# First loads as unbroken blocks, constants behind them on one queue, and another order of calls, in a hybrid attention block on eight cores

## The chip, the cores and the metric

The kernel runs on all 8 cores of one Trainium2 chip. Each core computes 128 of the 1024 tokens; nothing is exchanged between cores, and each core reads what it needs of the whole sequence itself. The metric is the time on the device of the slowest core, in microseconds. A core has the engines TensorE (PE), VectorE (DVE), ScalarE (ACT), GpSimd (POOL) and SyncE (SP), each of which works through its own list of instructions in order, and 16 DMA engines. Instructions of different engines are ordered by semaphores.

## The reference

One layer of a streaming encoder, all in float32:

```
h = RMSNorm(x);  z = h @ W_in            # [q | k | v][c_q | c_kv | k_rope][gate_A | gate_B]
y_A = sliding-window attention: 8 heads of 64, 2 key heads, window 128 in chunks of 64, ALiBi, learned sinks, QK-norm
y_B = latent attention: q from c_q (256), k and v from c_kv (128), 8 heads, 64 + 32 rotary, causal by chunks, QK-norm
m = sigmoid(gate_A) * (y_A @ W_branch_A) + sigmoid(gate_B) * (y_B @ W_branch_B)
x = x + m @ W_out
x = x + relu(RMSNorm(x) @ W_ff1)^2 @ W_ff2
```

## The kernel before

**Units.** The weights come in 106 units of mostly 128 x 1024 numbers (512 KB): 0 to 7 are the columns for q, k, v and c_q (`qkc_unit`), 8 and 9 those from c_q to the queries (`uq_unit`), 10 to 25 the gates (`gate_unit`), 26 to 33 the branches (`branch_unit`), 34 to 41 the output (`out_unit`), 42 to 105 the two layers of the FF. A unit is loaded into a slot by SP (`unit_load`, L484), rounded to a high part by ACT (`split_hi`, L680), and the remainder is taken by DVE (`split_lo`, L1392). PE (`unit`, L1031) multiplies three times: high by high, low by high, high by low. There are four buffers for the high part, so `split_hi(u)` waits until PE is through unit u - 4. A load waits until the unit before it in its slot has been used.

**Token tiles.** The latent attention needs keys and values of all 8 tiles of 128 tokens, n = 0 to 7, the core's own first. For tile n, `x_load` (L496) brings x transposed and `x_nat_load` (L503) brings it by token; `z_tile` (L1059) multiplies x with the 160 columns of c_kv and k_rope in plain float32; ACT copies that (`z_read`) and sums its squares (`z_squares`), and squares x (`x_square`); `ckv_transpose`, `ckvT_high` and `ckvT_low` turn c_kv around and split it; `kv_tile` (L1081) makes keys and values. The scales of tile n are computed on POOL (`token_scales`, L628, and `key_scales`, L646), in a chain of short operations. DVE reads the values times that scale (`v_read`), sums the squares of the keys (`key_sum`), scales and rotates the keys (`key_scale`, `rotate_key`, `key_rope`), and `key_transpose` (L1097) and `kT_read` store them transposed. POOL's list begins with the angles of the rotation (`angles`, L577), which need the positions and `small`, ACT takes their sines (`sines`), and `rope_tables` follows.

**The start.** `w_first` holds the 8 blocks of 160 columns for `z_tile`, the second four blocks in front of the first four, and behind them 23 columns of gains (`cols`). `first_load(i)` (L508) loads half i of it, and half i of x tile 0, as slices of larger tensors. `small` (the sinks, the gains of the rotation, the frequencies and the identity that PE transposes with) and the positions are loaded from ACT's queue (L745, L746). PE multiplies zeros (`warm`) until the first half is there. DVE multiplies each half with the gain (`wckv_scale`).

**The order.** The order on each engine is written out at the end of its block, with loops over the tiles. Between the tiles stand the gate units, two per tile, the steps of the sliding-window attention (`qa_transpose`, `ka_transpose`, `scores_a`, `exp_a`, `probs_a_transpose`, `values_a`), and `gate_bias`. Then the latent attention runs over 8 heads: `scores_b(h + 2)` between `probs_b_transpose(h)` and `values_b(h)`; ACT's `exp_b(h + 1)` and `pT_read(h)`, DVE's `row_max`, `k_low` and `pT_read`. Heads 3 to 7 use split keys. `gate_sigmoid` on ACT follows the last `exp_b`. After it come the branches, the output and the FF.

Of the kernel before, what the change touches and what calls it, by code (L numbers as in the profile page):

```python
# [26 lines left out]
P = 128  # L27
# [33 lines left out]
G_MIX, G_MLP, G_CQ, G_CKV, G_QA, G_KA, G_QB, G_KB, N_COLS = 0, 8, 16, 18, 19, 20, 21, 22, 23  # L61
R_SINK, R_GQ, R_GK, R_FREQ, N_ROWS = 0, 8, 40, 72, 88
# [38 lines left out]
def build(nc, t):  # L101
    with ExitStack() as ctx:
# [131 lines left out]
        w_first = place("w_first", [P, KD * CR + N_COLS])  # L234
# [248 lines left out]
        def _(sp):  # L483
# [24 lines left out]
            def first_load(i):  # L508
                k = slice(4 * i, 4 * i + 4)
                w = slice(0, 4 * CR) if i else slice(4 * CR, KD * CR + N_COLS)  # L510
                sp.dma_start(w_first[:, w], t["w_first"][:, w]).then_inc(wckv_landed[i], 16)
                sp.dma_start(xT[0][:, k, :], t["x_all"][0, :, k, :]).then_inc(x0_landed[i], 16)
# [22 lines left out]

            first_load(0)
            first_load(1)
            x_load(1)
            x_load(2)
            for u in range(U_QKC, U_UQ):  # L540
                unit_load(u)
                if u == 3:
                    key_positions_load()
            wkv_load()
            x_nat_load(0)
            unit_load(8)
            unit_load(9)
            x_nat_load(1)
            unit_load(10)
            unit_load(11)  # L550
            mask_loads()
            for n in range(3, T):
                x_load(n)
                unit_load(2 * n + 6)
                x_nat_load(n - 1)
                unit_load(2 * n + 7)
                if n == 5:
                    bias_load()
            x_nat_load(T - 1)
            for u in range(2 * T + 6, N_UNITS):  # L560
                if u == U_A + LATE_SLOTS:
                    own_load()
                unit_load(u)
            for i in range(len(OUT_PARTS)):
                store(i)
# [3 lines left out]
        def _(pool):  # L569
# [91 lines left out]

            angles()
# [4 lines left out]
            for n in range(T - 1):  # L667
                key_scales(n + 1)
                if n == 1:
                    halo_token_scales()  # L670
                elif n == 3:
                    query_scales()
                if n + 2 < T:
                    token_scales(n + 2)
                if n == 0:
                    own_token_scales()

        @block.scalar
        def _(act):
# [64 lines left out]
            def act_first():  # L744
                act.dma_start(pos_i[:, :], t["pos_cols"]).then_inc(pos_in, 16)  # L745
                act.dma_start(small[:, :], t["small"]).then_inc(small_in, 16)  # L746
                act.wait_ge(warm_ready, 1)
                link(act, act_step, act.activation(junk[0:1, P:CR], junk[0:1, 0:CR - P], ACT.Sin))
# [167 lines left out]

            act_first()
# [11 lines left out]
            z_squares(2)  # L929
            split_hi(2)  # L930
            split_hi(3)
            ckvT_high(1)
            split_hi(4)
            split_hi(5)
            sines()
            split_hi(6)
# [3 lines left out]
            split_hi(8)  # L940
            cq_read()
            kva_read()
            cqT_high()
            split_hi(9)
            k_square(0)
# [3 lines left out]
            x_square(1)  # L949
            for n in range(T):  # L950
                first_split, *other_splits = splits(n)
                if n:
                    split_hi(first_split)
                if n + 1 < T:
                    k_square(n + 1)
                if n + 2 < T:
                    ckvT_high(n + 2)
                if n == 0:
                    split_hi(first_split)
                if n in (4, 6):  # L960
                    exp_a(n // 2 - 2)
                    kT_read(n)
# [943 lines left out]
```

## Time and profile before

| | |
|---|---|
| median of 3 runs | 263.6 us (263.59 to 265.17) |
| the profiled execution | 264.24 us, span of its slowest core (core 1) 262.4 us |
| spans of the 8 cores | 260.6, 262.4, 261.0, 260.5, 260.0, 261.8, 259.9, 261.0 us |
| busy share of the span | PE 95%, DVE 81%, ACT 76%, POOL 28% |
| DMA | 67.53 MB, mean 257 GB/s |
| chain that ended last | PE 73%, DVE 10%, POOL 6%, no known wait 4%, DMA 3%, ACT 2% |

The profile shows the slowest core. A busy engine is one with an instruction running; PE's matmuls are pipelined and their ends modelled, so the weight loads (PEld) are listed beside them. A wait is put down to the releaser that came last. Times are from the start of the span. A plain float32 matmul has two records, so a `z_tile` of 8 has 16.

### The profile page before, as it was taken

To read this page: it belongs to the slowest core of one execution; us is meant where nothing else is said; L and a number is where in the kernel's file an instruction comes from. 1 tells how busy PE (TensorE), PEld (TensorE's weight loads), DVE (VectorE), ACT (ScalarE), POOL (GpSimd) and SP (SyncE) were. 2 spreads that over 40 slices of the span, in tenths; PEclk is the share of its full clock that TensorE was granted. 3 is DMA by queue.
4 is the path that set the end of the run, shared out by engine and by line. 5 is a ranking of instruction groups with operands and counts; after the bars stand their busy time and mean duration, and the time that the engine had idled before them with its cause. 6 is when DMAs were issued, how large, how long until landed. Compare 5 with 4: busy or idle time off the path is not lost.

```text
span 262.4 us, 3760 instructions; the slowest of 8 cores (259.9 to 262.4 us)
## 1 busy us (share of the span) xinstructions
PE 248.9 (95%) x1300; PEld 205.5 (78%) x1300; DVE 213.5 (81%) x286; ACT 199.9 (76%) x291; POOL 74.7 (28%) x116
## 2 busy tenths in 40 slices
PE   5699999799999999999999989999999999999995
PEld 5698877487889878499998768787888888888883
DVE  1349795978998699987876998996989898988882
ACT  2269685899889886967765667889999989777760
POOL 1789958598888462000000000000000000000000
PEclk9689999999999999999999999999999999999999
DMA  6999999999859884697034899999999999999002
GB/s 140 296 336 335 316 310 343 289 297 335 305 164 277 303 245 146 167 282 272 2 93 150 236 283 290 317 340 339 340 340 327 313 310 342 329 337 338 24 1 80
DMA packets 19491, 67.53 MB, mean 257 GB/s; under 512 B 2440, under 2 KB 2954, under 8 KB 19342
## 3 DMA queue, kind: packets, MB, share of 16 engines
q1 hardware_dynamic: 19024, 67.18, 79.9%
q10 hardware_dynamic: 448, 0.12, 0.3%
q8 instruction: 10, 0.16, 0.2%
q14 instruction: 9, 0.07, 0.1%
HBM read 66.76 MB, written 0.52 MB: 256 GB/s over the span
## 4 chain that ended last, share of the span: by engine, by line
PE 73%; DVE 10%; POOL 6%; issue 4%; DMA 3%; ACT 2%; SPq 0%; DVEq 0%; POOLq 0%; ACTq 0%
PE PS L1042 48%; PE PS L1051 7%; PE PS L1242 5%; PE PS L1071 4%; PE PS L1226 4%; DMA w_first<-in_w_first 3%; DVE w_lo L1405 2%; POOL k_scale L572 2%; PE PS L1094 2%; DVE w_lo L1407 2%; ACT w_hi L692 1%; PE PS L1175 1%; POOL qk_scale L572 1%; PE PS L1173 1%; DVE k_ss L1514 1%
## 5 line engine op out<-in xcount | busy, mean ns | idle before, releaser
L1407 DVE SCALAR_TENSOR_TENSOR w_lo<-raw,w_first,w_hi 128x1024 fp32r<-128x1024 f32 (+1 forms) x57 | 70.8, 1276 | 8.7 <-ACT w_hi L692 8.5
L692 ACT ACTIVATE w_hi<-raw,w_first 128x1024 fp32r<-128x1024 f32 (+2 forms) x58 | 63.8, 1130 | 7.8 <-DMA raw<-in_wg 3.6
L1405 DVE TENSOR_TENSOR w_lo<-raw,w_hi 128x1024 fp32r<-128x1024 f32 x48 | 57.7, 1222 | 5.9 <-ACT w_hi L692 5.9
L692 ACT ACTIVATE w_hi<-raw 128x1024 fp32r<-128x1024 f32 x48 | 50.1, 1058 | 11.3 <-PE PS L1042 11.1
L1071 PE MATMUL PS<-w_first,xT 128*128 128x160 f32 x128 | 21.5, 328 | 3.8 <-DMA xT<-in_x_all 2.5
L1071 PEld LDWEIGHTS PS<-w_first,xT 128*128 128x128 f32 x128 | 20.3, 213 | 4.3 <-issue 2.8
L1042 PE MATMUL PS<-w_hi,x2T_hi 128*128 128x512 f32 x64 | 20.6, 403 | 0.0
L1042 PE MATMUL PS<-w_lo,x2T_hi 128*128 128x512 f32 x64 | 20.2, 397 | 0.1
L1042 PE MATMUL PS<-w_hi,uT_hi 128*128 128x512 f32 x64 | 20.3, 397 | 0.0
L1042 PE MATMUL PS<-w_lo,uT_hi 128*128 128x512 f32 x64 | 20.1, 395 | 0.0
L1042 PE MATMUL PS<-w_hi,uT_lo 128*128 128x512 f32 x64 | 20.0, 394 | 0.0
L1042 PE MATMUL PS<-w_hi,x2T_lo 128*128 128x512 f32 x64 | 20.0, 393 | 0.0
L1042 PE MATMUL PS<-w_hi,hT_hi 128*128 128x512 f32 (+1 forms) x56 | 17.4, 404 | 0.0
L1042 PE MATMUL PS<-w_lo,hT_hi 128*128 128x512 f32 (+1 forms) x56 | 16.5, 385 | 0.8 <-DVE w_lo L1407 0.6
L1242 PEld LDWEIGHTS PS<-v_nat,pT 128*128 128x128 f32 x128 | 15.5, 192 | 1.3 <-ACT pT L871 0.7
L1042 PE MATMUL PS<-w_hi,hT_lo 128*128 128x512 f32 (+1 forms) x56 | 15.9, 377 | 0.0
L1242 PE MATMUL PS<-v_nat,pT 128*128 128x64 f32 x128 | 15.3, 272 | 0.0
L1042 PEld LDWEIGHTS PS<-w_lo,x2T_hi 128*128 128x128 f32 x64 | 11.9, 188 | 3.4 <-DVE w_lo L1407 0.6
L1042 PEld LDWEIGHTS PS<-w_lo,uT_hi 128*128 128x128 f32 x64 | 12.0, 188 | 3.0
L1042 PEld LDWEIGHTS PS<-w_hi,x2T_lo 128*128 128x128 f32 x64 | 12.0, 188 | 3.0
L1042 PEld LDWEIGHTS PS<-w_hi,uT_lo 128*128 128x128 f32 x64 | 12.0, 188 | 2.9
L864 ACT ACTIVATE probs<-PS,b_bias,qb_scale 128x1024 f32<-128x1024 f32 x8 | 9.7, 1208 | 6.1 <-DVE b_bias L1604 5.8
(244 smaller groups left out, 504.3 us busy)
## 6 DMA issues: line engine op xcount, KB each, us to landing
raw<-in_w SPq DMA_DIRECT2D x64, 512.0 KB, 8.1
raw<-in_wg SPq DMA_DIRECT2D x16, 512.0 KB, 12.8
raw<-in_wq SPq DMA_DIRECT2D x8, 512.0 KB, 14.0
x_nat<-in_x_tokens SPq DMA_DIRECT2D x8, 512.0 KB, 11.8
raw<-in_wo SPq DMA_DIRECT2D x8, 512.0 KB, 10.0
xT<-in_x_all SPq DMA_DIRECT2D x7, 512.0 KB, 14.3
raw<-in_wa SPq DMA_DIRECT2D x4, 512.0 KB, 10.7
raw<-in_wb SPq DMA_DIRECT2D x4, 512.0 KB, 4.4
```

What stands on the lines that cost most here:

```text
L572: return pool.tensor_tensor(out, in_, minus_half[0:in_.shape[0], 0:in_.shape[1]], ALU.pow)
L692: act.activation(w_hi[u % HI_RING][:, start:w], raw[s][:, start:w], ACT.Copy, scale=1.0 if g is None else g).then_inc(hi_done, 1)
L864: act.activation(probs[h % 2][:, :], pair(s_pair(h)), ACT.Exp, bias=b_bias[:, h:h + 1], scale=qb_scale[:, h:h + 1], accum_out=b_sum[:, h:h ...
L1042: ins = pe.matmul(out, sides[low_side], w[:, c], start=first and n == 0, stop=last and n == 2)
L1051: ins = pe.transpose(out_of(i), tile, ident[0:k, 0:k])
L1071: ins = pe.matmul(PS[:, z_bank(n), 0:CR], xT[n % 3][:, k, :], w_ckv[k], start=k == 0, stop=k == KD - 1)
L1094: ins = pe.matmul(out, a, w[:, c], start=i == 0, stop=i == 2)
L1173: pe.matmul(out, pt_own[:, g, :], kva_own[:, 1, n, :], start=g == 0, stop=False, skip_group_check=True)
L1226: ins = pe.matmul(out, q, k[:, c], start=i == 0, stop=i == len(products) - 1)
L1242: ins = pe.matmul(PS[:, 6, h * V_DIM:(h + 1) * V_DIM], pT[h % 2][:, k, :], v_nat[:, k, h * V_DIM:(h + 1) * V_DIM], start=k == 0, stop=k == ...
L1405: dve.tensor_tensor(w_lo[s][:, 0:w], raw[s][:, 0:w], hi, ALU.subtract).then_inc(unit_ready, 1)
L1407: dve.scalar_tensor_tensor(out=w_lo[s][:, 0:w], in0=raw[s][:, 0:w], scalar=g, in1=hi, op0=ALU.mult, op1=ALU.subtract).then_inc(unit_ready, 1)
```

## The change

1. `w_first` is given as two tensors that are each contiguous, `w_first` (the first four blocks and the gains, padded from 23 to 64 columns) and `w_second`; the two halves of x tile 0 come from a tensor `x_first` in which each half is contiguous.
2. The loads of `small` and the positions move from ACT's list to SP's, behind x tile 1.
3. The order of the calls is written out call by call on every engine. On POOL it is the order of before. On SP, PE, ACT and DVE it differs up to the end of the attention; after it only a few transposes and splits change places by a unit or a few.
4. `branch_unit(26)` stands ahead of the probabilities of head 0 and therefore waits for `yAT_ready`.

```diff
-                w = slice(0, 4 * CR) if i else slice(4 * CR, KD * CR + N_COLS)
-                sp.dma_start(w_first[:, w], t["w_first"][:, w]).then_inc(wckv_landed[i], 16)
-                sp.dma_start(xT[0][:, k, :], t["x_all"][0, :, k, :]).then_inc(x0_landed[i], 16)
+                w = slice(0, 4 * CR) if i else slice(4 * CR, KD * CR + N_COLS_PADDED)
+                sp.dma_start(w_first[:, w], t[("w_first", "w_second")[i]]).then_inc(wckv_landed[i], 16)
+                sp.dma_start(xT[0][:, k, :], t["x_first"][i]).then_inc(x0_landed[i], 16)
+
+            def small_loads():
+                sp.dma_start(small[:, :], t["small"]).then_inc(small_in, 16)
+                sp.dma_start(pos_i[:, :], t["pos_cols"]).then_inc(pos_in, 16)
...
             def act_first():
-                act.dma_start(pos_i[:, :], t["pos_cols"]).then_inc(pos_in, 16)
-                act.dma_start(small[:, :], t["small"]).then_inc(small_in, 16)
...
-                if u == U_B:
+                if u == U_A:
+                    pe.wait_ge(yAT_ready, 1)
+                elif u == U_B:
                     pe.wait_ge(yBT_ready, 1)
...
+        "w_second": ckv[:, KD // 2:].reshape(P, -1),
+        "w_first": np.concatenate([ckv[:, 0:KD // 2].reshape(P, -1),
...
+        m["x_first"] = x_columns[tiles[0]].reshape(P, 2, KD // 2, P).transpose(1, 0, 2, 3)
```

The new orders, with several calls to a line. SP, to unit 24 (the rest as before):

```
first_load(0) first_load(1) x_load(1) small_loads x_load(2) unit_load(0..7) wkv_load x_nat_load(0) unit_load(8)
x_load(3) key_positions_load unit_load(9) x_nat_load(1) x_load(4) unit_load(10..12) x_nat_load(2) x_load(5) unit_load(13..15)
x_nat_load(3) unit_load(16,17) x_nat_load(4) x_load(6) unit_load(18) bias_load mask_loads unit_load(19) x_nat_load(5)
unit_load(20) x_load(7) unit_load(21..23) x_nat_load(6) x_nat_load(7) unit_load(24) ...
```

PE, from the last `qkc_unit` to the yB transposes:

```
ckv_transpose(2) cq_transpose kv_tile(0) z_tile(3) kv_tile(1) uq_unit(0) uq_unit(1) z_tile(4) ckv_transpose(3) key_transpose(0)
kv_tile(2) gate_unit(0) gate_unit(1) z_tile(5) key_transpose(1) gate_unit(2) kv_tile(3) gate_unit(3..5) key_transpose(2)
gate_unit(6) ckv_transpose(4) qa_transpose ckv_transpose(5) gate_unit(7) ka_transpose kv_tile(4) key_transpose(3) z_tile(6)
qb_transpose gate_unit(8) scores_a(0) kv_tile(5) gate_unit(9) ckv_transpose(6) key_transpose(4) z_tile(7) probs_a_transpose(0)
gate_unit(10) kv_tile(6) values_a(0) gate_unit(11) ckv_transpose(7) key_transpose(5) gate_unit(12) scores_a(1) first_scores
kv_tile(7) gate_unit(13) key_transpose(6) gate_unit(14) probs_a_transpose(1) gate_unit(15) values_a(1) key_transpose(7)
yA_transpose scores_b(0) scores_b(1) branch_unit(26) probs_b_transpose(0) scores_b(2) values_b(0) probs_b_transpose(1)
scores_b(3) scores_b(4) probs_b_transpose(2) values_b(1) values_b(2) probs_b_transpose(3) scores_b(5) scores_b(6)
probs_b_transpose(4) values_b(3) values_b(4) probs_b_transpose(5) scores_b(7) branch_unit(27) probs_b_transpose(6) values_b(5)
probs_b_transpose(7) values_b(6) values_b(7) branch_unit(28) yB_transpose
```

ACT, from `split_hi(6)` to the branches:

```
split_hi(6) z_squares(2) ckvT_high(1) sines split_hi(7) wkv_high x_square(0) cq_read kva_read cqT_high split_hi(8) k_square(0)
split_hi(9) x_square(1) k_square(1) ckvT_high(2) z_read(3) z_squares(3) split_hi(10) qb_read split_hi(11) ckvT_high(3)
z_squares(4) split_hi(12) kT_read(0) x_square(2) halo_scales k_square(2) query_squares split_hi(13) split_hi(14) kT_read(1)
split_hi(15) k_square(3) x_square(3) z_read(4) split_hi(16) z_squares(5) split_hi(17) kT_read(2) ckvT_high(4) z_read(5)
qaT_read x_square(4) kaT_read split_hi(18) k_square(4) ckvT_high(5) kT_read(3) window_values exp_table qT_read split_hi(19)
x_square(5) z_read(6) z_squares(6) split_hi(20) exp_a(0) kT_read(4) k_square(5) ckvT_high(6) split_hi(21) pt_own_read(0)
split_hi(22) split_hi(23) x_square(6) z_read(7) z_squares(7) k_square(6) ckvT_high(7) kT_read(5) split_hi(24) x_square(7)
split_hi(25) q_high exp_a(1) k_square(7) kT_read(6) split_hi(26) pt_own_read(1) split_hi(27) split_hi(28) kT_read(7) yAT_high
exp_b(0) k_high(3) exp_b(1) pT_read(0) k_high(4) exp_b(2) pT_read(1) k_high(5) exp_b(3) pT_read(2) k_high(6) exp_b(4) pT_read(3)
split_hi(29) k_high(7) split_hi(30) exp_b(5) pT_read(4) exp_b(6) pT_read(5) gate_sigmoid exp_b(7) pT_read(6) pT_read(7)
```

DVE, to the end of the sliding-window attention:

```
clear wckv_scale(0) hT_low(0) wckv_scale(1) hT_low(1) halo_low ckvT_low(0) split_lo(0..6) ckvT_low(1) split_lo(7) wkv_low q_read
cqT_low window_squares split_lo(8) v_read(0) key_sum(0) key_distance split_lo(9) rotate_key(0) ckvT_low(2) key_scale(0)
key_rope(0) key_sum(1) score_gains v_read(1) split_lo(10) split_lo(11) split_lo(12) own_sums ckvT_low(3) rotate_key(1)
key_scale(1) key_rope(1) key_sum(2) v_read(2) split_lo(13) split_lo(14) rotate_key(2) split_lo(15) query_sums key_scale(2)
key_rope(2) key_sum(3) split_lo(16) scale_own split_lo(17) ckvT_low(4) v_read(3) rotate_key(3) rotate_query key_scale(3)
key_rope(3) split_lo(18) key_sum(4) ckvT_low(5) gate_bias(0) v_read(4) rotate_key(4) key_scale(4) key_rope(4) split_lo(19)
scores_a_bias(0) split_lo(20) v_read(5) key_sum(5) ckvT_low(6) rotate_key(5) split_lo(21) pt_halo_read(0) key_scale(5)
key_rope(5) yA_read(0) split_lo(22) key_sum(6) ckvT_low(7) v_read(6) rotate_key(6) split_lo(23) scores_a_bias(1) key_scale(6)
key_rope(6) split_lo(24) first_row_max key_sum(7) split_lo(25) rotate_key(7) pt_halo_read(1) v_read(7) key_scale(7) key_rope(7)
split_lo(26) yA_read(1) gate_bias(1) row_max(0) yAT_low row_max(1) q_low pT_read(0) ...
```

## Rows read from the trace of the kernel before

**Rows 1.** Stretches: start:end and length, busy time of engines, granted clock, DMA share, GB/s.
```profile
5.00:10.00 5.00, 1.32 (x8) 1.11 (x8) 1.03 (x3) 0.83 (x2) 2.45 (x5) 0.86 0.87 257
10.00:15.00 5.00, 4.99 (x19) 4.99 (x20) 2.25 (x3) 1.69 (x7) 4.41 (x8) 0.50 0.99 320
...
33.15:68.20 35.05, 31.94 (x173) 25.82 (x174) 28.41 (x60) 29.01 (x59) 26.67 (x38) 1.00 1.00 317
68.20:108.50 40.30, 39.98 (x232) 32.78 (x230) 36.30 (x74) 34.25 (x68) 23.83 (x39) 1.00 0.69 217
```

**Rows 2.** Timeline of 0 to 22 us: start, us, engine, line, operation, [idle before, releaser].
```profile
7.50 0.43 POOL L587 TENSOR_TENSOR ang<-pos_c,small 128x144 f32<-128x144 f32 x1 [2.29 <-DMA small<-in_small]
...
9.13 0.82 DVE L1421 TENSOR_TENSOR w_first<-w_first 128x640 f32<-128x640 f32 x1 [3.97 <-DMA w_first<-in_w_first]
...
10.01 6.18 PE L1071 MATMUL PS<-w_first,xT 128*128 128x160 f32 x24 [1.34 <-DVE w_first L1421]
...
16.14 2.34 PE L1071 MATMUL PS<-w_first,xT 128*128 128x160 f32 x16
```

**Rows 3.** Loads of the first 3 us: KB, us from issue to landing.
```profile
xT<-in_x_all SPq DMA_DIRECT2D x1, 512.0 KB, 8.5
...
small<-in_small ACTq DMA_DIRECT2D x1, 108.0 KB, 6.2
```

**Rows 4.** Timeline of PE from 33 us.
```profile
33.58 0.44 PE L1051 MATMUL PS<-small,cq_nat 128*128 128x128 f32 x2 [0.47 <-ACT cq_nat L771]
```

**Rows 5.** Waits of PE's weight loads, 33 to 68 us: in total, times, longest.
```profile
PEld PS L1051 <- issue: 1.8, 3, 0.6
PEld PS L1051 <- ACT z_c L708: 1.7, 1, 1.7
PEld PS L1042 <- DVE w_lo L1407: 1.4, 2, 1.0
```

**Rows 6.** Timeline of ACT, 42 to 66 us.
```profile
44.46 1.15 ACT L692 ACTIVATE w_hi<-raw,w_first 128x1024 fp32r<-128x1024 f32 x1 [2.24 <-DMA raw<-in_wg]
...
46.97 1.15 ACT L692 ACTIVATE w_hi<-raw,w_first 128x1024 fp32r<-128x1024 f32 x1 [1.37 <-DMA raw<-in_wg]
```

**Rows 7.** Timeline of 22 to 42 us: scale of the first tile, and its use.
```profile
33.02 0.73 POOL L572 TENSOR_TENSOR cx_scale<-cx_ms,minus_half 128x2 f32<-128x2 f32 x1
...
36.24 0.75 DVE L1519 TENSOR_SCALAR v_nat<-PS,cx_scale 128x512 f32<-128x512 f32 x1
```

**Rows 8.** Page part 5: the splits on DVE and ACT, busy us and mean ns of one.
```profile
L1407 DVE SCALAR_TENSOR_TENSOR w_lo<-raw,w_first,w_hi 128x1024 fp32r<-128x1024 f32 (+1 forms) x57 | 70.8, 1276 | 8.7 <-ACT w_hi L692 8.5
L692 ACT ACTIVATE w_hi<-raw,w_first 128x1024 fp32r<-128x1024 f32 (+2 forms) x58 | 63.8, 1130 | 7.8 <-DMA raw<-in_wg 3.6
```

**Rows 9.** Timeline of PE, 103 to 152 us: transposes of head 0.
```profile
109.15 1.09 PE L1051 MATMUL PS<-small,probs 128*128 128x128 f32 x8 [0.65 <-ACT probs L864]
```

**Rows 10.** Timeline of ACT, 104 to 152 us: last exp, its transposes, the sigmoid.
```profile
133.63 1.21 ACT L864 ACTIVATE probs<-PS,b_bias,qb_scale 128x1024 f32<-128x1024 f32 x1 [2.23 <-DVE b_bias L1604]
...
134.82 0.59 ACT L871 ACTIVATE pT<-PS 128x512 f32<-128x512 f32 x1
135.43 1.28 ACT L879 ACT_TABLE_LOAD   x1
136.72 1.91 ACT L879 ACTIVATE gate<-gate 128x2048 f32<-128x2048 f32 x1
```

**Rows 11.** Chain that ended last, in order of time: start, us, what.
```profile
70.74 2.17 PE PS L1071 x16
...
76.78 1.39 PE PS L1094 x6
...
133.87 0.88 PE PS L1051 x8
134.75 1.40 PE PS L1042 x6
136.15 1.73 PE PS L1242 x16
```

## Prediction before the run

> **What bounds the kernel now.** I read the table of stretches first [rows 1], then the first 17 us and its loads [rows 2, 3], then who made TensorE (PE) and ScalarE (ACT) wait in the key stage [rows 4 to 6], and last the orders of ACT, VectorE (DVE) and GpSimd (POOL) where the change rewrites them.
>
> PE sets the time. In the key stage, 33.15 to 68.2 us, it is busy 31.94 of 35.05 us, in the next 40.30 us all but 0.32 [rows 1]. What is left to gain is the start, the 3.11 us of the key stage, and little else; no edit removes a matmul.
>
> At the start PE waits for loads. The scaling of the second half of the first weights starts when they land, at 9.13; the 24 records of the rest of key tiles 0 and 1 begin at 10.01 and take 6.18 us, where tile 2 takes 2.34 for 16 [rows 2]. The granted clock says why: 0.50 in 10 to 15 us, the lower of the two levels (1.2 GHz), after the gaps while the loads came. From 5 to 10 us the DMA engines move 257 GB/s, from 33 us on 317 [rows 1]: the first loads are slower than they could be.
>
> In the key stage two kinds of wait stand out. ACT stood 2.24 and 1.37 us for two loads of gate weights [rows 6], and PE's weight load then 1.7 us for the z of tile 3, which ACT had read late [rows 5]. The DMA engines are full there, so this is a matter of which load is ahead of which. The other kind is POOL, whose chain of small operations ends in the scale of a token tile [rows 7].
>
> **The change part by part.**
>
> *First loads.* The two halves of x and of the weights come from blocks of their own, and small (108 KB) and positions leave ACT's queue and go behind x tile 1 on SP's. Ahead of the second half of x about 0.11 MB of small is then gone: at 257 GB/s 0.4 us. If the unbroken blocks bring the stretch from 257 to 317 GB/s [rows 1], the some 1.8 MB that arrive by 10 us take 5.7 us in place of 7.0, another 1.3. Nothing before shows the same bytes both ways, so the bounds are -0.5 (the blocks help nothing, and hT_low(0), now ahead of the second scaling on DVE, holds it up) and 2.5 (the clock rises earlier too: 24 records at tile 2's pace would take 3.5 of 6.18). I take 1.4, small's 0.4 and three quarters of 1.3, because the four loads are a good half of those bytes and the rest follows the same queue. **+1.4.**
>
> *The constants' own wait.* small lands 6.2 us after an issue at 1.18, and POOL's angles start at 7.50; the whole of its chain to the first scales ends at 33.74 [rows 2, 3, 7], 26.25 us later. Behind x tile 1, which now lands 8.5 us after its issue at 2.57, so at 11.1 [rows 3], small lands at some 10.4 (11.2 with no faster loads, 9.3 with the best). The scales are then ready at 36.65, v_read(0) (0.75 [rows 7]) at 37.4, and kv_tile(1) waits for it. By then PE, from the transposes at 33.58 [rows 4] less 1.4, has done 0.44 of them, kv_tile(0) (1.39) and the z_tile(3) moved ahead of it (2.17) [rows 11]: 36.2. It would wait 1.2. As uq_unit, which follows, needs unit 9's split, queued on DVE right behind that v_read, I count 1.0, and as bounds 0 and 2.5. **-1.0.** sines() on ACT waits for POOL's angles, some 3 us later than now; queued behind it is split_hi(7), whose buffer comes free only when PE is through unit 3, about as late. I cost that at nothing, and at 1 without the cover.
>
> *Key stage.* z_tile(3), (4) and kv_tile(1), (2) go ahead of gate unit 0, and x tiles 3 to 5 ahead of the gate rows. PE has work while the gate rows land, and ACT's two waits [rows 6] have the later place of gate units 0 to 3 as a cover of some 4 us. PE's idle time of 3.11 falls, but the 0.47 of cq_transpose, which waits for cq_read in both [rows 4], stays, and some 0.3 of the copies right behind it: 2.3 goes. PE's weight loads show more than the matmuls, whose ends are modelled: 1.7, 1.4 and 1.8, so 4.9 [rows 5]. Halfway is 3.6, which I take. **+3.6**, bounds 2.3 and 4.9. New waits: z_tile(5) needs ckvT_low(3), which stands on DVE behind three splits of 1.28 [rows 8] and own_sums, while PE has two gate units of 1.4: 0.5. Later values_a(0) waits for pt_halo_read(0), behind key_sum(5), which waits for k_square(5), and split 21: 0.5; and probs_a_transpose(1) for kT_read(6), which stands on ACT behind exp_a(1) and k_square(7): 0.3. These are estimates from the queues laid side by side with the splits at 1.28 and 1.13 [rows 8], bounds 0 and 3. **-1.3.** The 0.32 of idle time up to 108.5 mostly goes: **+0.3.** SP: the masks now come after the bias; scores_a(0) needs them at about 70 us. Some 18.5 MB are issued up to them, which at 317 and 257 GB/s [rows 1] have landed by 58 and 72: nothing, or up to 2 if the queue is slow. x_nat loads still wait for the squares, with x tile 5 and units 13 to 15 queued behind the first such wait; at 317 GB/s the queue holds several us of loads, so nothing runs dry.
>
> *Attention.* branch unit 26 fills the 0.65 that PE waits for the first exp [rows 9]: **+0.65**. Against it: gate_sigmoid moves from behind exp_b(7) to ahead of it. The sigmoid needed a table load of 1.28 after exp [rows 10], so exp_b(7) now needs one more. On ACT, from the transpose of head 5: pT_read 0.55, load 1.28, sigmoid 1.91, load 1.28, exp 1.30, pT_read(6) 0.5, together 6.8, until the transposes of head 7 may start. PE has scores_b(7) 1.40, unit 27 1.40, transposes 0.88, values 1.73 [rows 11], 5.4. It waits 1.4; bounds 0.1 (no second load) and 2. **-1.4.** The Trainium skill (ScalarE: Activation LUTs, "Table sets: the hidden batching unit") says to finish one set of functions before going to the next, and prices a switch at about 2.66 us with its drain. By that price the two switches would hold ACT 2.8 us longer, and the sum would end 2.8 us higher; the trace disagrees on the size, since the sigmoid starts 1.29 us after its load.
>
> *Branches, FF.* The same units in nearly the same order at the pace of PE; a few transposes move by a unit. I cost it at nothing: ACT and DVE have slack of a split there, and without it a wait of up to 0.5.
>
> **Sum.** 1.4 - 1.0 + 3.6 - 1.3 + 0.3 + 0.65 - 1.4 = 2.25. The profiled execution took 264.24 (262.4 of span and 1.84 around it), so 262.0; it lies 0.64 above the median of 263.6, so **261.3** on the median's scale.
>
> **Rivals.**
> *Everything falls well* (0.18). The loads come as the best bound has it and the new waits vanish: 2.5 + 4.9 + 0.3 + 0.65 - 1.4 less some 1.4 still waited for, about 5.6: 258.0. For it: POOL and DVE have gaps. Against: DVE and ACT are above 80% busy in the key stage [rows 1], so a wait of one soon stands behind the other.
> *Unbroken blocks change nothing* (0.12), so the change doesn't do what it says. The start brings 0.3: 262.4. For it: the DMA engines are already 0.87 busy from 5 to 10 us [rows 1], so slow packets rather than gaps.
> *The gate rows stay late* (0.16). They now lie behind x tiles 3 to 5, 1.5 MB or 4.7 us of the queue; if that outweighs PE's later need, ACT waits again, the key stage returns 1.0 in place of 3.6: 263.9. ACT's waits [rows 6] speak for it, the other work that PE has ahead of gate unit 0 against it.
> *POOL becomes the bound* (0.12), on the other side. If small lands at 11.5 and POOL's chain takes 3 us more because more of it lies beside DVE's splits, kv_tile(1) starts near 41.5 and waits 5 us instead of 1.0; the sum becomes -1.7, so 265.3. It decides from a landing of small, or a delay in the chain, that puts the first scales past 39.5.
>
> **Numbers.** The forecast has 0.42. About 1%, 2.6 us, is what a measurement can tell from no change: faster means below 261.0, slower above 266.2. Of the forecast, whose own range is 259.8 to 262.8, some 0.22 lies below, with the first rival 0.40, and 0.02 of the second: 0.42. Slower is most of the last rival, with its bounds: 0.10. The rest, 0.48, is within 1%. The range, 258.2 to 264.6, leaves out the upper part of the POOL case and the best of the first.
>
> **What would show it.** Scaling of the second weights before 8.0 us, and PE's 24 records from about 8.5. POOL's first angle near 10.4, kv_tile(1) near 37.4, waiting for v_read. No wait of ACT over 0.5 us for gate rows. A second table load before exp_b(7) and a PE wait of 1 to 1.5 us before the last transposes of probs. The yB transposes 2.0 to 2.5 us earlier than now, and the same distance from there to the end. I am wrong if the start gains nothing, if ACT still waits for gate rows, or if PE's idle time after 68 us exceeds 3 us.

## The result, and the profile after

The changed kernel took 270.9 us (median of 10), beside 263.8 for the kernel before: ratio 1.024, 95% interval 1.018 to 1.030. The forecast was 261.3, with a range up to 264.6. It is slower, clear of no change, though the interval leaves open whether by more than 2%; and it is slower by a way that no step of the sum and no rival had.

Spans and mean granted clock of TensorE (PE) by core, the profiled execution of after (268.0 us):

```profile
core 0: 265.7 us, clock 0.974
core 1: 261.0 us, clock 0.985
core 2: 259.0 us, clock 0.992
core 3: 259.3 us, clock 0.991
core 4: 261.8 us, clock 0.987
core 5: 266.2 us, clock 0.968
core 6: 265.4 us, clock 0.974
core 7: 262.4 us, clock 0.979
```

Cores 2 and 3 are shorter than any core in the profiled execution of before (259.9 and more); cores 0, 5 and 6 are 6 to 7 us longer than they, with less clock. A core whose clock stays at 1.00 behind the start, as theirs does, is called undisturbed below. Other executions look alike, with other cores as the long ones: spans of 259.2 to 269.1, 259.2 to 269.6, 259.0 to 266.5. The slowest of eight sets the time, so a loss that hits some cores, others each time, is nearly always in it. (Ratios leave out executions in which one die is over 1% longer than the other at a lower clock, as happens with the kernel before too; three of the changed kernel are left, with a mean of 270.2 us, and the four others under 272 us have a mean of 270.1.)

Where cores 3 and 5 part, in stretches (columns as in [rows 1]); first core 3, then core 5:

```profile
133.00:138.00 5.00, 3.34 (x32) 3.23 (x30) 2.56 (x4) 3.77 (x7) 0.00 (x0) 1.00 0.89 251
138.00:150.00 12.00, 11.87 (x69) 9.65 (x68) 9.97 (x13) 6.14 (x9) 0.00 (x0) 1.00 0.44 131
...
133.00:138.00 5.00, 3.34 (x28) 3.17 (x27) 3.12 (x5) 4.36 (x5) 0.00 (x0) 0.90 0.84 307
138.00:150.00 12.00, 12.00 (x51) 11.22 (x50) 4.36 (x6) 1.84 (x3) 0.00 (x0) 0.50 0.01 2
```

In both, PE is idle for 1.66 of the first 5 us. Then core 3 goes on at 1.00 and has 69 records of products and transposes in the next 12 us, core 5 at 0.50, the lower of the two levels (1.2 GHz), and has 51. Rows of ACT and PE from the timeline of core 5 show what came ahead:

```profile
131.08 1.28 ACT L994 ACT_TABLE_LOAD   x1
132.38 1.91 ACT L994 ACTIVATE gate<-gate 128x2048 f32<-128x2048 f32 x1
133.93 1.90 PE L1466 MATMUL PS<-v_nat,pT 128*128 128x64 f32 x16
134.31 1.28 ACT L979 ACT_TABLE_LOAD   x1
135.60 1.21 ACT L979 ACTIVATE probs<-PS,b_bias,qb_scale 128x1024 f32<-128x1024 f32 x1
137.48 1.94 PE L1275 MATMUL PS<-small,probs 128*128 128x128 f32 x8 [1.66 <-ACT probs L979]
139.22 6.93 PE L1466 MATMUL PS<-v_nat,pT 128*128 128x64 f32 x32
```

The sigmoid, with its table load and the second one that exp then needs, holds exp of head 7; PE is through the values of head 5 at 135.8 and waits. Behind the wait the 8 transposes take 1.94 us (1.06 on core 3) and the values of heads 6 and 7 take 6.93 (3.68 on core 3). The clock is back at about 150 us, in the branch units. So far this is only an order of events: all eight cores have the same wait, and five of them keep their clock.

The stretches of [rows 1] on core 3, first before, then after, and rows of the start and the sines after:

```profile
33.15:68.20 35.05, 32.50 (x181) 26.43 (x180) 28.77 (x62) 29.36 (x57) 27.70 (x41) 1.00 1.00 327
68.20:108.50 40.30, 39.35 (x232) 32.41 (x231) 36.27 (x73) 34.34 (x69) 22.33 (x35) 1.00 0.75 234
...
33.15:68.20 35.05, 34.56 (x198) 29.43 (x197) 33.11 (x72) 32.01 (x62) 30.34 (x49) 1.00 0.99 325
68.20:108.50 40.30, 39.04 (x224) 31.46 (x223) 34.38 (x70) 34.60 (x69) 24.09 (x36) 1.00 0.79 236
```
```profile
7.62 0.82 DVE L1752 TENSOR_TENSOR w_first<-w_first 128x640 f32<-128x640 f32 x1 [1.28 <-DMA w_first<-in_w_second]
8.79 5.17 PE L1295 MATMUL PS<-w_first,xT 128*128 128x160 f32 x24 [2.15 <-DMA xT<-in_x_first]
11.14 0.19 POOL L691 CAST pos_c<-pos_i 128x9 f32<-128x9 int32 x1 [10.31 <-DMA pos_i<-in_pos_cols]
28.71 0.32 ACT L877 ACTIVATE sin_t<-ang 128x144 f32<-128x144 f32 x1 [3.11 <-POOL ang L706]
30.34 0.85 PE L1266 MATMUL PS<-w_hi,hT_hi 128*128 128x512 f32 x3 [1.39 <-ACT w_hi L809]
31.82 0.85 PE L1266 MATMUL PS<-w_lo,hT_hi 128*128 128x512 f32 x3 [0.63 <-DVE w_lo L1738]
83.76 1.08 PE L1397 MATMUL PS<-kva_own,pt_own 128*128 128x64 f32 x8 [0.59 <-DVE pt_halo L1909]
```

PE's idle time in the key stage falls on core 3 from 2.55 to 0.49 us, and over the eight cores from a mean of 2.4 to 0.5; the 3.11 of [rows 1] belong to core 1, the longest of them. From 68 to 108 us it rises from 0.95 to 1.26, and as 0.65 of the 0.95 are the wait for the first exp [rows 9], which is gone, the rest rises from 0.3. Two waits are new: 2.0 us at 29 to 32, where ScalarE (ACT) waits for the sines with a split queued behind them, and 0.59 at 83. Behind these, too, some cores fall to 0.50: cores 4 and 7 at 31 to 38 us, for 6.8 and 3.4 us, and cores 1 and 7 at 84 to 92, for 3.4.

### The profile page after: what moved, and what is told of

It reads as the page before. It is cut to its first block, busy times and chain, and to the rows that moved or that the text cites. A ratio compares the mean times of both kernels' runs of the same rounds, so it can differ in the third digit from the quotient of the medians.

```text
span 266.2 us, 3762 instructions; the slowest of 8 cores (259.0 to 266.2 us)
## 1 busy us (share of the span) xinstructions
PE 252.9 (95%) x1300; PEld 211.4 (79%) x1300; DVE 212.7 (80%) x286; ACT 200.9 (75%) x292; POOL 75.4 (28%) x116
## 4 chain that ended last, share of the span: by engine, by line
PE 65%; DVE 10%; ACT 9%; POOL 6%; issue 4%; DMA 3%; SPq 1%; DVEq 0%; ACTq 0%; POOLq 0%
PE PS L1266 40%; PE PS L1275 7%; PE PS L1466 6%; PE PS L1450 4%; DVE w_lo L1736 3%; DMA pos_i<-in_pos_cols 3%; PE PS L1318 3%; PE PS L1295 3%; ACT w_hi L809 2%; POOL ang L702 2%; DVE w_lo L1738 2%; POOL ang L703 1%; ACT sc_a L948 1%; ACT kT L857 1%; POOL ang L700 1%
## 5 line engine op out<-in xcount | busy, mean ns | idle before, releaser
L1466 PEld LDWEIGHTS PS<-v_nat,pT 128*128 128x128 f32 x128 | 18.1, 227 | 0.6 <-ACT pT L986 0.2
L1466 PE MATMUL PS<-v_nat,pT 128*128 128x64 f32 x128 | 18.3, 309 | 0.0
L681 POOL TENSOR_TENSOR k_scale<-k_ms,minus_half 128x8 f32<-128x8 f32 x8 | 14.1, 1763 | 0.7
```

What stands on the lines that cost most here:

```text
L681: return pool.tensor_tensor(out, in_, minus_half[0:in_.shape[0], 0:in_.shape[1]], ALU.pow)
L1466: ins = pe.matmul(PS[:, 6, h * V_DIM:(h + 1) * V_DIM], pT[h % 2][:, k, :], v_nat[:, k, h * V_DIM:(h + 1) * V_DIM], start=k == 0, stop=k == ...
```

## Experiments

Theory "wait": PE's wait for the late exp is what ends in the lower clock. Rivals: the regrouped order of attention does it by itself ("order"); it is the table load or the sigmoid; it belongs to the executions, not to the kernel ("chip").

**Sigmoid behind** (e1). The changed kernel with

```diff
-            gate_sigmoid()
             exp_b(7)
             pT_read(6)
             pT_read(7)
+            gate_sigmoid()
```


> The changed kernel with one thing moved: ScalarE's sigmoid of the gate rows stands behind the last two copies of transposed probabilities instead of ahead of the exponential of head 7. Theory 'wait': in the changed kernel PE waits 1.66 us for that exponential, and on several cores its granted clock falls to 0.50 right behind this wait (13.6 us long, about 5.5 us dearer). Then here the wait is under 0.4 us, no core shows 0.50 between 130 and 150 us, undisturbed cores span 257 to 258 us (259.0 and 259.3 before the move), the slowest 259 to 261 because of the short drops at 31 to 38 and 84 to 92 us that stay, and the time is 261 to 263 us. Rival 'order': the regrouped calls of attention (pairs of values behind each other) lose the clock by themselves; the wait goes, but 0.50 between 130 and 150 us stays on some cores and the time is 266 to 270 us. Rival 'chip': the low clock belongs to executions and not to this kernel; the kernel before, run beside it, then shows it mid-run too, and this stays at 268 to 271 us.

262.9 us, ratio 0.9945 (0.9921 to 0.9969). Stretches of core 6:

```profile
133.00:138.00 5.00, 5.00 (x36) 4.45 (x34) 3.65 (x5) 2.14 (x4) 0.00 (x0) 1.00 0.21 79
138.00:150.00 12.00, 11.98 (x79) 10.43 (x79) 9.64 (x13) 8.76 (x10) 0.00 (x0) 1.00 0.43 164
```

PE has no wait, and no core of the eight is under 1.00 between 126 and 150 us. One call moved is worth 3% (1.0242 to 0.9945); "order" and "chip" fall. The short falls at 31 to 38 and 84 to 92 us stay, as expected.

**The wait in the order of before** (e3). The kernel before, gate_sigmoid ahead of exp_b(7) and pT_read(6):

```diff
             for h in range(B_HEADS):
+                if h == B_HEADS - 2:
+                    gate_sigmoid()
                 if h + 1 < B_HEADS:
                     exp_b(h + 1)
                 pT_read(h)
...
-                if h == B_HEADS - 2:
-                    gate_sigmoid()
```

> The kernel before with one thing moved: ScalarE's sigmoid stands ahead of the exponential of head 7 (and of the copy of head 6) as in the changed kernel, PE's order of attention is the one of before. Both theories expect a wait of PE of 1.5 to 2 us at about 136 us, before the values of head 6. 'Wait': some cores show a granted clock of 0.50 behind it, those span 266 to 268 us and the time is 267 to 270 us. 'Order': the clock stays at 1.00 on all cores after 20 us; the time rises by the wait alone, to 265 to 266 us.

267.5 us, ratio 1.0149 (1.0117 to 1.0181). Core 3:

```profile
133.63 0.63 PE L1042 MATMUL PS<-w_hi,yAT_lo 128*128 128x512 f32 x2
135.88 3.21 PE L1242 MATMUL PS<-v_nat,pT 128*128 128x64 f32 x16 [1.62 <-ACT pT L871]
...
144.91 0.71 PE L1042 MATMUL PS<-w_hi,yAT_hi 128*128 128x512 f32 x2
```

The same kind of wait, in another place and in the old order, and three of eight cores lose the clock behind it: 16 products of the values take 3.21 us instead of 1.89. On core 3, the worst, 0.50 lasts 6.8 us, on cores 1 and 2 3.4: the loss is shorter than in the changed kernel, and so is the time lost.

**Sigmoid left, wait made shorter** (e5). The changed kernel; on ACT pT_read(6) goes ahead of exp_b(7), on PE values_b(6) ahead of probs_b_transpose(7).

```diff
             gate_sigmoid()
-            exp_b(7)
             pT_read(6)
+            exp_b(7)
             pT_read(7)
...
-            probs_b_transpose(7)
             values_b(6)
+            probs_b_transpose(7)
             values_b(7)
```

> The changed kernel, its sigmoid and second load of the exponential's table left where they are, ahead of the exponential of head 7; only ScalarE's copy for head 6 goes ahead of that exponential, and PE takes the values of head 6 (1.9 us) before the transposes of head 7. So PE's one wait of 1.66 us should become two, about 0.4 us before the transposes and 0.7 before the last values. Theory 'one long wait': 0.50 between 130 and 150 us is gone from all cores or left on one at most, undisturbed cores span 258.5 us, the time is 262 to 265. Rival 'table load or sigmoid': it is not PE's wait but ScalarE's doubled table load with the sigmoid between; the drop stays on 3 or more of 8 cores, the time at 266 to 270 us. Rival 'any wait': waits of 0.4 to 0.7 us are enough to lose the clock, as the one of 0.59 us at the first values of branch A seems to be, and the drop stays on some cores.

264.8 us, ratio 1.0011 (0.9978 to 1.0044). Both table loads and the sigmoid are where they were, and between 130 and 155 us 0.50 is gone from all eight cores. One wait is left, before the last values (core 1, waits of PE from 125 to 150 us, and the stretch):

```profile
PE PS L1466 <- DVE pT L1941: 0.9, 1, 0.9
```
```profile
138.00:150.00 12.00, 11.00 (x58) 8.72 (x58) 10.53 (x13) 6.68 (x8) 0.00 (x0) 1.00 0.53 149
```

So it is PE's wait, not the table load. A wait of 0.9 here left the clock at 1.00, while 0.59 at 83 us ends in 0.50 on some cores: the length alone does not decide, and what does is open.

**Branch unit 28 between the last transposes and the values** (e9), the wait of 1.66 left; the changed kernel with

```diff
             probs_b_transpose(7)
+            branch_unit(28)
             values_b(6)
             values_b(7)
-            branch_unit(28)
             yB_transpose()
```

> The changed kernel with its wait of 1.66 us left as it is, and branch unit 28 (12 products of 512 columns, 1.6 to 1.9 us) taken between the last transposes and the last 16 and 16 products of the values. Theory 'wait, then what follows': the granted clock still falls to 0.50 behind the wait on some cores, but comes back within 3 to 7 us instead of 13.6, as it did at 84 to 92 us and in the kernel before with the sigmoid ahead; it costs 1.5 to 3 us instead of 5.5, the slowest core spans 261 to 264 and the time is 263 to 266 us. Rival 'fixed length': the low clock lasts 13 us whatever follows, the time is 267 to 270 us.

267.4 us, 1.0124 (1.0061 to 1.0187), from two executions. Four cores still fall to 0.50 behind the wait, and now for 3.4 us instead of 13.6 (granted 0.84 and 0.73 in 134 to 138 and 138 to 142 us on core 1). The expectation held there and missed on the time: yB comes later in this order, PE waits 0.8 us for it, and undisturbed cores span 261 to 262.

**The other falls** (e6). e1, and on PE and VectorE (DVE):

```diff
-            values_a(0)
             gate_unit(11)
+            values_a(0)
...
-            yA_read(0)
             split_lo(22)
+            yA_read(0)
```

> The kernel with the sigmoid behind (first experiment) and one more move: the first values of branch A stand behind gate unit 11 on PE (VectorE's read of them behind the split of unit 22), so that PE has 1.9 us of work while VectorE's halo copy ends. Theory 'wait': the waits of 0.59 us there and the granted clock of 0.50 at 84 to 92 us on some cores both go; undisturbed cores span 256.5 to 257.5 us, the slowest 258.5 to 260 (drops at 30 to 38 us stay), the time is 260 to 262 us against 262.9 of the first experiment. Rival: that drop comes from the matrix products of the scores and transposes there and stays; the time stays at 262.5 to 263 us.

261.6 us, ratio 0.9898 (0.9859 to 0.9937). Stretch 84 to 92 us, core 3 of e1 and core 3 of e6:

```profile
84.00:92.00 8.00, 8.00 (x42) 6.79 (x42) 5.57 (x12) 4.97 (x13) 5.32 (x9) 0.79 0.65 225
```
```profile
84.00:92.00 8.00, 7.74 (x49) 6.61 (x47) 6.93 (x16) 6.92 (x16) 4.96 (x10) 1.00 0.79 270
```

With the 0.59 us covered, no core falls there (four of eight in e1). The intervals of e6 and e1 overlap, so a gain in time over e1 is likely but not shown.

**Constants early** (e2: small and positions back on ACT's queue, in the changed kernel; e4: the same in e1; e8: in e6).

```diff
             x_load(1)
-            small_loads()
             x_load(2)
...
             def act_first():
+                act.dma_start(pos_i[:, :], t["pos_cols"]).then_inc(pos_in, 16)
+                act.dma_start(small[:, :], t["small"]).then_inc(small_in, 16)
```

> The changed kernel with the two constant loads (small, positions) back on ScalarE's queue at the very start; attention as in the changed kernel. Theory 'constants': GpSimd begins its angles at 7 to 8 us instead of 11.1, the sines no longer hold ScalarE (3.1 us of idle time before 28.7 us), the last query unit's w_hi is ready in time, so PE's waits of 1.4 and 0.6 us at 29 to 32 us go and with them the clock of 0.50 at 31 to 38 us on some cores; undisturbed cores span 256.5 to 257.5 us. The drop at 136 to 150 us stays, the slowest core spans 263 to 266, the time is 265 to 268 us. Rival 'moves on': kv_tile(1) or the uq units wait instead, undisturbed cores stay at 259 us and the time at 268 to 271 us. Rival 'contention': the constants slow the first blocks, whose second half lands 0.5 to 1 us later, and half of the 2 us is lost again.

> The changed kernel with both moves: sigmoid behind the last copies, constants back on ScalarE's queue. 'Wait' and 'constants' together: no 0.50 after 20 us but for the short one at 84 to 92 us, undisturbed cores span 255 to 256 us, the slowest 256 to 259, the time 258 to 261 us, faster than both kernels. 'Order': 263 to 267 us with 0.50 between 130 and 150 us. 'Moves on': undisturbed cores 257 to 258 us, the time 260 to 263 us.

> Constants early, sigmoid behind and values of branch A behind, all three. Theory 'wait': no 0.50 after 20 us on nearly all cores; cores span 255 to 259 us, spread by transfers of the key stage, the time is 259.5 to 261.5 us, the fastest of all. Rival 'transfers decide': the clock stays at 1.00, but the key stage waits for the second uq unit's weights and for GpSimd's scales as in the kernel with two moves, some core in each execution spans 260, and the time is 261.5 to 263 us.

269.8, 262.8 and 262.1 us; ratios of the last two 0.9948 (0.9921 to 0.9975) and 0.9917 (0.9884 to 0.9949). The waits at 29 to 32 us and the 0.50 at 31 to 38 are gone in all three. The time is not: it equals, within the intervals, that of the kernels without the move (e1 for e4, e6 for e8). Core 2 of e4, waits from 36 to 70 us:

```profile
PE PS L1276 <- DVE k_nat L1880: 1.9, 1, 1.9
PE PS L1296 <- ACT junk L830: 1.8, 1, 1.8
...
ACT w_hi L808 <- DMA raw<-in_wuq: 1.6, 1, 1.6
DVE k_nat L1856 <- POOL k_scale L680: 1.6, 2, 0.9
```

PE, 2 us ahead, meets the transfers: ACT waits for the second uq unit's weights, PE then 1.8 us behind ACT and 1.9 for keys that wait for GpSimd's (POOL's) scale. The DMA engines are at 0.98 of their time there. "Moves on" and "transfers decide" fit: in its profiled execution e8 has seven cores at 254 to 257 us, and core 6 at 262.8, whose PE has both waits, at 2.3 and 1.9 us:

```profile
PE PS L1296 <- ACT junk L830: 2.3, 1, 2.3
PE PS L1276 <- DVE k_nat L1880: 1.9, 1, 1.9
```

Behind each of the two this core falls to 0.50 for some 3.4 us, which "transfers decide" did not expect; core 2 of e4, with waits of 1.8 and 1.9, keeps 1.00.

**Sines behind split_hi(7) and wkv_high()** (e12, and again e16: e6 with this third move). e12 ran on a chip that granted 0.81 for long stretches to every kernel (before: 270.0 us):

```diff
-            sines()
             split_hi(7)
             wkv_high()
+            sines()
```

> The kernel with sigmoid and first values of branch A behind, and a third move on ScalarE: the sines stand behind the split of query unit 7 and the split of wkv, the constants stay where the change put them. Theory 'wait': PE's waits of 1.4 and 0.6 us at 28 to 32 us go, and the 0.50 at 30 to 38 us with them; no core shows 0.50 after 16 us; undisturbed cores span 255.5 to 256.5 us, the time is 259.5 to 261 us. Rival 'transfers decide': as with early constants, the two microseconds come back as waits at 38 to 42 and 60 to 80 us on some core of each execution, the time is 261 to 262.5 us.

> Sigmoid, first values of branch A and sines behind, as in an earlier run on a chip that granted 0.81 for long stretches (ratio 0.9929 there). Theory 'wait': no 0.50 after 16 us but behind the waits at 30 to 42 us on a core or two; undisturbed cores span 255.5 to 257 us; the time is 260 to 262 us, ratio 0.985 to 0.992, about as with two moves. Rival 'transfers decide': undisturbed cores at 257.5 to 258.5, the time at 262 to 263 us.

268.1 us, 0.9929 (0.9908 to 0.995). Again no more than with two moves. e16 has no ratio; its cores with a mean clock of 0.98 or more span 256 to 259 us, but for one of 261.6.

**Each part alone**, its edit the lines of the change's diff for that part and the rest as before: the loads (e7, e15), the key stage (e11, e14), attention with the sigmoid behind (e10) and exactly as changed (e13). e7, e10 and e11 ran on the chip with 0.81.

> The kernel before with the first part of the change alone: first loads as unbroken blocks, constants behind them on SyncE's queue, the order of VectorE's first two scalings; key stage and attention as before. Theory 'constants': 24 records begin about 1.2 us earlier, but GpSimd begins at 11 us instead of 7.5, the sines hold ScalarE until 28.7 us with two splits of query units behind them, and PE waits 3 to 4.5 us between 24 and 32 us; some cores show 0.50 behind that; the time is 264.5 to 267 us, not faster than before. Rival 'blocks': the constants are hidden and the 1.2 to 1.4 us of the start come through, 262 to 263 us.

> The kernel before with the changed order of attention and of what follows it on PE, ScalarE and VectorE, the sigmoid behind the last copies (as in the first experiment); loads and key stage as before. Theory 'wait': without ScalarE's late exponential the regrouped order loses no clock; PE's wait of 0.65 us at 109 us is filled by branch unit 26; undisturbed cores span 259.3 to 260 us, the time is 262.8 to 263.6 us against about 264. Rival 'order': 0.50 between 110 and 150 us on some cores, the time at 265 us or more.

> The changed kernel with the loads and the attention of before: the new order of the key stage alone. The prediction put 3.6 us of waits that go against 1.3 us of new ones, 2.3 us in all. Theory 'wait': undisturbed cores span 258 to 258.7 us, so those 2.3 us are there, but the wait of 0.59 us at the first values of branch A ends in 0.50 on one to three cores of eight, about 2 us each; the slowest spans 260 to 261, the time is 262 to 263 us. Rival 'transfers decide': the stage's transfers run at 0.99 of their rate from 15 to 68 us, waits that go come back as waits for the second uq unit's weights, undisturbed cores stay above 259.5 us and the time at 263 to 264.

> The kernel before with the changed order of attention and of what follows it, the sigmoid ahead of the exponential of head 7 as in the change; loads and key stage as before. Theory 'wait': PE waits 1.5 to 1.8 us before the last transposes, 0.50 follows on two to five cores of eight for about 13 us, undisturbed cores span 260.5 to 262 us, the slowest 266 to 268: the time is 268 to 271 us, 1.6 to 2.5% over the kernel before, so that this part alone carries the whole loss. Rival: the loss needs the key stage's waits as well; the time is 264.5 to 267 us.

> The changed key stage alone (loads and attention of before), as in an earlier run on a chip that granted 0.81 for long stretches. On a chip with full clock, theory 'wait': undisturbed cores span 258 to 259 us, 2 us less than before; 0.50 for 3 to 4 us behind the wait of 0.59 us at the first values of branch A on one to three cores; the time is 262 to 264 us, ratio 0.99 to 1.00. Rival 'key stage loses by itself': 1.4% slower here too, 267 to 268 us, with 0.50 at more places.

> The first loads and the constants' place alone (key stage and attention of before), as in an earlier run on a chip that granted 0.81 for long stretches; there it was 1.0015. Theory 'constants': PE waits 1.5 to 3.5 us for w_hi between 24 and 31 us, since the sines hold ScalarE until about 28.7 us; the 1.2 us of the start are given back; some cores show 0.50 behind the wait, the time is 263.5 to 266 us. Rival 'blocks': 262 to 263 us.

| part alone | us, before beside it | ratio (95%) |
|---|---|---|
| loads, e15 | 264.3, 264.4 | 0.9984 (0.9964 to 1.0003) |
| loads, e7 | 270.4, 270.0 | 1.0015 (0.9994 to 1.0037) |
| key stage, e14 | 268.5, 264.4 | 1.0100 (1.0067 to 1.0132) |
| key stage, e11 | 273.1, 270.0 | 1.0141 (1.0099 to 1.0182) |
| attention as changed, e13 | 270.7, 264.4 | 1.0211 (1.0153 to 1.0268) |
| attention, sigmoid behind, e10 | 269.1, 270.0 | 0.9967 (0.9944 to 0.9990) |

The attention as changed, alone, carries nearly the whole 1.0242. Six of its eight cores fall to 0.50, for 10.2 us each; core 0:

```profile
133.00:138.00 5.00, 3.33 (x28) 3.23 (x27) 2.35 (x4) 3.56 (x6) 0.00 (x0) 0.91 0.64 238
138.00:150.00 12.00, 11.98 (x51) 10.55 (x51) 5.62 (x9) 3.51 (x5) 0.00 (x0) 0.61 0.12 41
```

The loads alone bring nothing. Rows of core 0 of e15, waits of PE from 16 to 40 us, and the stretch behind them:

```profile
PE PS L1046 <- ACT w_hi L698: 1.9, 1, 1.9
PE PS L1046 <- DVE w_lo L1411: 0.9, 2, 0.6
```
```profile
30.00:34.00 4.00, 3.59 (x10) 2.65 (x11) 3.95 (x3) 3.96 (x6) 3.92 (x4) 0.57 1.03 312
```

The key stage alone loses 1.0%, against my expectation of a gain: the waits of e4 (1.9 for the z of a tile, 1.9 for keys, on its core 2) and 0.50 at 84 to 92 us on two cores.

The parts do not add up. The ratios of e10, e14 and e15 multiply to 1.005, and all three parts together (e1) gave 0.9945. In e1 PE's idle time from 33 to 68 us is 0.3 to 0.6 on every core, in e14 0.1 to 3.3, and e14 begins that stage earlier (first transposes of c_q at 31.5 to 33.9 us, in e1 at 33.4 to 35.9). It fits that the late sines of the new loads keep PE from running into the transfers: with the constants early (e4, otherwise as e1) the idle time is 0.2 to 4.1 again.

**A gain that nobody planned** (e17, e18). On core 3 of after, 113.1 us pass from the first yB transpose (142.21) to the last product, on every core of before 115.3. Each pair of 512-column products of the FF starts 0.455 us after the one before it, where it was 0.467, at a granted clock of 1.00 in both; the branch units (144.79 to 148.06 us on core 3 of after) keep 0.467, though their weights moved as well. All runs with the new loads have the short step, all with the old ones the long one. The new loads make w_first 1344 columns wide instead of 1303, and this puts every tile that is placed behind it, the unit weights among them, 160 bytes further. e17 is the kernel before with that alone; e18 has the attention of e10 as well:

```diff
-        w_first = place("w_first", [P, KD * CR + N_COLS])
+        w_first = place("w_first", [P, KD * CR + 64])
```


> The kernel before with one number changed: the tile of the first weights is placed 1344 columns wide instead of 1303 (41 columns stay unused), so that all tiles behind it lie 160 bytes further; no load, no order of calls is changed. Theory 'placement': from the FF products on, two products of 512 columns follow each other in 0.455 us instead of 0.467, the stretch from the yB transposes to the end is 2 to 2.3 us shorter, nothing changes ahead of attention, undisturbed cores span 257.7 to 259 us and the time is 261.5 to 262.5 us against about 264 (ratio 0.990 to 0.994). Rival 'loads': the step stays at 0.467 and the time at that of the kernel before, ratio 0.998 to 1.002.

> The kernel before with the placement of the first weights and the changed order of attention with the sigmoid behind the last copies; loads and key stage as before. Theory: the gains of both add, 2.2 us of pace and 0.6 to 0.9 us of attention (0.9967 measured alone on another chip), no 0.50 behind attention; undisturbed cores span 257 to 258 us, the time is 260.5 to 261.8 us, ratio 0.985 to 0.991, as fast as the changed kernel with its waits mended. Rival: the shorter pace leaves PE waiting for the splits or the loads of the units, and half of it is lost again, ratio 0.992 to 0.995.

e17: 262.1 us beside 264.3, 0.9913 (0.9881 to 0.9944). e18: 260.8, 0.9878 (0.9845 to 0.9911), the fastest median here. PE at 226 us, in core 1 of e14 (old placement) and core 1 of e17:

```profile
226.12 0.63 PE L1182 MATMUL PS<-w_hi,uT_hi 128*128 128x512 f32 x2
226.59 0.62 PE L1182 MATMUL PS<-w_lo,uT_hi 128*128 128x512 f32 x2
227.06 0.63 PE L1182 MATMUL PS<-w_hi,uT_lo 128*128 128x512 f32 x2
```
```profile
226.08 0.61 PE L1042 MATMUL PS<-w_hi,uT_hi 128*128 128x512 f32 x2
226.53 0.62 PE L1042 MATMUL PS<-w_lo,uT_hi 128*128 128x512 f32 x2
226.99 0.62 PE L1042 MATMUL PS<-w_hi,uT_lo 128*128 128x512 f32 x2
```

The placement is the cause; why 160 bytes make this difference, and for which operand, was not tried.

## Why the prediction was wrong

**The step that failed** is the last term of attention: "It waits 1.4; bounds 0.1 (no second load) and 2", and with it -1.4 in the sum. The mechanism was right, and so, nearly, was the size of the wait: a second table load, 1.66 us. What failed is that a wait of PE was costed at its own length. On three to six cores of eight it is followed by 10 to 13.6 us at 0.50 (after and e13), some 5 to 6 us more in the changed kernel, and the slowest core sets the time. The trace of before had shown such a thing once, the 0.50 "after the gaps while the loads came" [rows 1], and I used it for the start alone. The other cores of that trace show that it is a draw there too: from 10 to 13 us only cores 1 and 2 are below 1.00, and core 1 is the longest. e1, e5 and e13 show what the wait in attention leads to. The Trainium skill (TensorE: Matmul & The Clock Gate, "HAM oscillation — how this bites in real kernels") warns that idle gaps of PE bring the lower clock back; the gaps that it warns of are longer than the 1.66 us here, and the measurement decides.

**The price of the switch.** In the chain the sigmoid starts 1.30 us after the start of its table load (131.08 to 132.38) and exp 1.29 us after its own (134.31 to 135.60). The Trainium skill (ScalarE: Activation LUTs, "What ACT_TABLE_LOAD costs") has about 2.66 us with the drain for a switch to another set. The measurement decides.

**First loads**, +1.4: the 24 records begin at 8.79, 1.2 earlier [rows 2], the second scaling at 7.62 (forecast: before 8.0). The two rows are of different cores; the z of tile 2, which comes next, begins 1.1 us earlier in the mean of the eight cores (14.2 for 15.3). Near enough. But the part's real gain was the placement, 2.2 us in what I called "Branches, FF" and costed at nothing.

**The constants**, -1.0: POOL begins at 11.14 (10.4). Wrong in place and half in size: kv_tile(1) starts at 37.78 with no wait. The 2.0 us are lost behind the sines, which the prediction named and did "cost that at nothing, and at 1 without the cover". The cover, split_hi(7)'s buffer being late as well, was not there: PE is through unit 3 at 23.5, and the sines start at 28.71. The transposes of c_q, with which the key stage begins, then come at 34.1 in the mean of the eight cores, 1.4 later than before (some 0.3 of it is a transpose that now goes first), where the prediction had them 1.4 earlier. With that, the loads alone come to nothing: 2.2 and 1.1 gained, 2.0 to 2.8 (e15) and some clock lost.

**Key stage**, +3.6 less 1.3: no wait of ACT for gate rows, as forecast; 2.1 us of PE's idle time go on core 3 and 1.9 in the mean, below the lower bound (2.3), so taking the weight loads' waits half into account was too much. values_a(0) waits 0.59 (0.5), z_tile(5) not at all (0.5). From 68 to 108 us I had +0.3, and it is -0.9. That the stage runs at the rate of its transfers, so that PE's gains can come back as other waits, was left out: alone it loses 1%.

**The rivals**: POOL as the bound, the one on the slower side, did not happen; the gate rows were not late. None concerned the granted clock. On cores 2 and 3 the change is worth 1.7 us (259.0 and 259.3 beside a mean of 260.9), not far from the 2.25 of the sum, and that is luck: their yB transposes come at 141.97 and 142.21, no earlier than before (140.6 to 143.2, in the mean 141.7), where the prediction had them 2.0 to 2.5 us earlier and nothing behind them. All of the gain lies behind them, in the placement.

## What to carry to other kernels

Cost a new wait of TensorE with what can follow it, and on many cores by the slowest one: a loss that three cores in eight draw is paid in nearly every execution. Read the granted clock of all cores before the change, as a loss of this kind may already be there on some. Time each part of a combined change alone, and the placement that it brings along too: here one part alone cost 2%, one 1%, and the gain came from 41 unused columns; but do not expect the parts to add up. Where the DMA engines are full, a wait taken from TensorE can come back at the next late load.

## What the runs showed of the hardware

- A wait of PE of 1.6 to 1.7 us in attention came with a granted clock of 0.50 on 3 of 8 cores (after, e3), 4 (e9) or 6 (e13) of the profiled executions, on none without it (e1) or with 0.9 us in its place (e5). By the spans, other cores are the long ones in other executions. The low stretch lasted 13.6 us (after) or 10.2 (e13) with transposes and 64-column products behind the wait, 3.4 with a branch unit between them (e9).
- The same 512-column products of the FF follow each other in 0.467 or 0.455 us a pair, at a granted clock of 1.00, by where the tiles lie: 160 bytes (e17).
- One chip granted 0.81 for long stretches to every kernel (before: 270.0 us there, 263.8 to 264.4 on the others).
